# Encoder layer on 8 cores: raw weight pieces, splits, roots and u2 scaling reordered around the first norm

### What is the reference?

```python
mix = jnp.concatenate([_rms_norm(o_a, grp_norm_a), _rms_norm(o_m, grp_norm_b)], axis=-1) @ w_out
x = _layer_norm(alpha * x + g1 * mix, ln1_g, ln1_b)

u2 = _layer_norm(x) * (1 + sc2) + sh2
f = (jax.nn.silu(u2 @ w_gate) * (u2 @ w_up)) @ w_down
return _layer_norm(alpha * x + g2 * f, ln2_g, ln2_b)
```

### What does the change do?

- The raw tiles 8 to 11 trade places in memory: 8 and 9 now lie where weights of the modulation had been, and are loaded once those are used, ahead of the wait for the last pair of heads. Pieces 10 and 11 are loaded right behind piece 7, ahead of the gain and bias of the first norm.
- ScalarE and VectorE split pieces 8 to 11, not 8 and 9 alone, ahead of the first norm; the two that ScalarE copies between the two roots are now 12 and 13.
- The roots of the early group norms run one step sooner on ScalarE.
- ScalarE scales all four pairs of u2's tiles; VectorE had scaled the last two pairs.
- In chunk 0 the passes with u2's high part are issued ahead of those with its low part, and wait for the high part alone. The small matmuls that combine the quarters' moments stand ahead of the second pair of pieces.
- VectorE makes the prompt's u2 ahead of its splits of pieces 16 and 17.

```diff
--- before.py
+++ after.py
@@ -196,7 +196,7 @@
     ring = [[m(f"piece_{s}{r}", [P, D], dt) for s, dt in part_kinds] for r in range(RING // 2)]
     m = region(20, 68)
     ring += [[m(f"piece_{s}{r}", [P, D], dt) for s, dt in part_kinds] for r in range(RING // 2, RING)]
-    raws = [r[0] for r in ring] + [region(a, a + 4)(f"piece_raw{RING + n}", [P, D]) for n, a in enumerate((68, 139, 95, 99))]
+    raws = [r[0] for r in ring] + [region(a, a + 4)(f"piece_raw{RING + n}", [P, D]) for n, a in enumerate((95, 99, 68, 139))]
 
     m = region(95, 111)
     m.at += 8 * K
@@ -738,20 +738,31 @@
                 pe.wait_ge(S["hidden_ready"], c + 1)
                 unit(("hid", c), [tr(hid_s[:, b * P:(b + 1) * P], b * P, P) for b in range(2)])
 
-            def chunk_samples(c, pr, between=None):
+            def chunk_samples(c, pr, between=()):
 
                 if c >= 2 and pr == 0:
                     pe.wait_ge(S["hidden_ready"], c - 1)
                 for a in range(2):
-                    if a and between:
-                        mix_quarters(between)
+                    if between and between[0] == a:
+                        mix_quarters(between[1])
                     n = PIECES_OUT + 4 * c + 2 * pr + a
                     low_made(pe, n)
-                    for jj in range(2):
-                        j = 4 * pr + 2 * a + jj
-                        if c == 0 and jj == 0:
-                            pe.wait_ge(S["u2_lo"], j // 2 + 1)
-                        ins = three(bank[2 + c % 2][:, :], [u2h[:, j, :], u2l[:, j, :]], [x[:, jj * 512:(jj + 1) * 512] for x in ring[n % RING][1:]], j == 0, j == KT - 1)
+                    out = bank[2 + c % 2][:, :]
+                    parts = [[x[:, jj * 512:(jj + 1) * 512] for x in ring[n % RING][1:]] for jj in range(2)]
+                    if c == 0:
+
+                        pair = 2 * pr + a
+                        pe.wait_ge(S["u2_hi"], pair + 1)
+                        for jj in range(2):
+                            for half in range(2):
+                                pe.matmul(out, u2h[:, 2 * pair + jj, :], parts[jj][half], start=pair + jj + half == 0, stop=False)
+                        pe.wait_ge(S["u2_lo"], pair + 1)
+                        for jj in range(2):
+                            ins = pe.matmul(out, u2l[:, 2 * pair + jj, :], parts[jj][0], start=False, stop=pair == 3 and jj == 1)
+                    else:
+                        for jj in range(2):
+                            j = 4 * pr + 2 * a + jj
+                            ins = three(out, [u2h[:, j, :], u2l[:, j, :]], parts[jj], j == 0, j == KT - 1)
                 ins.then_inc(S["out_done" if pr else "st_used"], 1)
 
             def chunk_prompt(c, pr):
@@ -766,10 +777,10 @@
                 ins.then_inc(S["st_pair"], 1)
 
 
-            chunk_samples(0, 0, 1)
-            chunk_samples(0, 1)
+            chunk_samples(0, 0)
+            chunk_samples(0, 1, (0, 1))
             chunk_samples(1, 0)
-            chunk_samples(1, 1, 2)
+            chunk_samples(1, 1, (0, 2))
             pe.wait_ge(S["u2_ready"], 3)
             unit(("u2", 2), [tr(u2_q[:, b * P:(b + 1) * P], b * P, P) for b in range(2)])
             freed(pe, ("u2", 2))
@@ -901,15 +912,19 @@
 
             sp.wait_ge(S["ada_used"], 3 * KT)
             sp.dma_start(xown_q[:, :], i["x_quarters"]).then_inc(S["xown_in"], 16)
+            for n in (RING, RING + 1):
+                load_piece(n)
             sp.wait_ge(S["scored"], NH)
             sp.dma_start(xown[:, :], i["x"][OWN_SLOT]).then_inc(S["xown_in"], 16)
 
             sp.wait_ge(S["pv_done"], PAIRS)
             load_piece(RING - 1)
+            for n in (RING + 2, RING + 3):
+                load_piece(n)
             for v, g in enumerate(("ln1_g", "ln1_b")):
                 sp.dma_start(ln1[:, v, :], i[g][0, :].partition_broadcast(P)).then_inc(S["ln1_in"], 16)
             sp.dma_start(ln1_q[:, :, :], i["ln_quarters"][:, 0:2, :]).then_inc(S["ln1_in"], 16)
-            for n in range(RING, PIECES_OUT + 6):
+            for n in range(RAWS, PIECES_OUT + 6):
                 load_piece(n)
 
             for g in range(3):
@@ -1119,7 +1134,7 @@
                     freed(act, ("o", 5))
                     act.wait_ge(S["mod_sum"], 4)
                     group_squares(GROUPS_EARLY)
-                if n == NORM_STEP:
+                if n == NH:
                     group_roots(GROUPS_EARLY)
                 if n == NORM_STEP + 1:
                     mix_hi(0)
@@ -1129,8 +1144,9 @@
             group_squares([(SAMPLE, 1)])
             group_roots([(SAMPLE, 1)])
             piece_hi(PIECES_OUT - 1)
+            piece_hi(PIECES_OUT)
             mix_hi(1)
-            for n in range(PIECES_OUT, PIECES_OUT + 2):
+            for n in range(PIECES_OUT + 1, PIECES_OUT + 4):
                 piece_hi(n)
 
             def take_part(n_pairs, done, src=bank[4]):
@@ -1150,23 +1166,21 @@
                 root_of(S[done], S[rooted], 1)
                 if n == 0:
                     for m_ in (2, 3):
-                        piece_hi(PIECES_OUT + m_)
+                        piece_hi(PIECES_OUT + 2 + m_)
 
             freed(act, ("mod", 3))
-            src = take(("u2", 0))
             for pair in range(4):
-                tiles = slice(2 * pair, 2 * pair + 2)
-                if pair < 2:
-                    for j in (2 * pair, 2 * pair + 1):
-                        ins = act.activation(u2f[:, j, :], src[:, j * P:(j + 1) * P], ACT.Identity, bias=modt[:, SAMPLE, 2, j:j + 1], scale=modt[:, SAMPLE, 3, j:j + 1])
-                    if pair == 1:
-                        ins.then_inc(t_free[place["u2", 0][0]], 1)
-                        freed(act, ("u2", 0))
-                    else:
-                        link(ins)
-                if pair == 2:
-                    freed(act, ("u2", 1))
+                g, tiles = pair // 2, slice(2 * pair, 2 * pair + 2)
+                src = take(("u2", g))
+                for j in (2 * pair, 2 * pair + 1):
+                    ins = act.activation(u2f[:, j, :], src[:, (j - 4 * g) * P:(j - 4 * g + 1) * P], ACT.Identity, bias=modt[:, SAMPLE, 2, j:j + 1], scale=modt[:, SAMPLE, 3, j:j + 1])
+                if pair % 2:
+                    ins.then_inc(t_free[place["u2", g][0]], 1)
+                    freed(act, ("u2", g))
+                else:
+                    link(ins)
                 act.activation(u2h[:, tiles, :], u2f[:, tiles, :], ACT.Copy).then_inc(S["u2_hi"], 1)
+
             def chunk_first(c):
 
                 act.wait_ge(S["out_done"], c + 1)
@@ -1190,7 +1204,6 @@
                 for n in which:
                     piece_hi(n)
 
-            pieces_hi(12, 13)
             root_quarters(1)
             pieces_hi(14, 15, 16)
             root_quarters(2)
@@ -1512,7 +1525,7 @@
             group_norm(SAMPLE, 1, 4).then_inc(S["mix_ready"], 1)
             piece_lo(PIECES_OUT - 1)
             mix_lo(1)
-            for n in range(PIECES_OUT, PIECES_OUT + 2):
+            for n in range(PIECES_OUT, PIECES_OUT + 4):
                 piece_lo(n)
 
             HALVES = (slice(0, D // 2), slice(D // 2, D))
@@ -1595,23 +1608,17 @@
                 dve.tensor_tensor(u2l[:, tiles, :], u2f[:, tiles, :], u2h[:, tiles, :], ALU.subtract).then_inc(S["u2_lo"], 1)
 
             residual_quarters(1, g1_q[:, :], xown_q[:, :], res_q[:, :])
-            freed(dve, ("mod", 3))
-            src = take(("u2", 1))
-            for j in range(4, KT):
-                ins = dve.tensor_scalar(u2f[:, j, :], src[:, (j - 4) * P:(j - 3) * P], modt[:, SAMPLE, 3, j:j + 1], modt[:, SAMPLE, 2, j:j + 1], ALU.mult, ALU.add)
-            ins.then_inc(free(("u2", 1)), 1)
             split_u2(0)
             moments_quarters(res_q[:, :])
             split_u2(1)
-            piece_lo(PIECES_OUT + 2)
-            split_u2(2)
-            piece_lo(PIECES_OUT + 3)
-            split_u2(3)
             def pieces_lo(*which):
                 for n in which:
                     piece_lo(n)
 
-            pieces_lo(12, 13)
+            piece_lo(12)
+            split_u2(2)
+            split_u2(3)
+            piece_lo(13)
             variance_quarters(1)
             root_quarters(1)
             link(affine_quarters(x1_q[:, :], res_q[:, :], ln1_q))
@@ -1620,7 +1627,7 @@
             variance_quarters(2)
             root_quarters(2)
             dve.tensor_scalar(u2_q[:, :], x1_q[:, :], qlast[:, 0:1], qstd[:, :], ALU.subtract, ALU.mult).then_inc(S["u2_ready"], 1)
-            pieces_lo(16, 17)
+            freed(dve, ("mod", 3))
 
             def chunk_first(c):
                 dve.wait_ge(S["silu_ready"], c + 1)
@@ -1647,6 +1654,7 @@
                 dve.wait_ge(S["gu_pr"], c + 1)
                 dve.tensor_tensor(hid_p[:, tiles, :], silu_p[:, :, :], gu_p[:, 2:4, :], ALU.mult).then_inc(S["hid_pr"], 1)
 
+            pieces_lo(16, 17)
             chunk_first(0)
             pieces_lo(18, 19)
             chunk_second(0)
```

### What does the profiler show before the change?

One profiled execution on the slowest core, in us unless ns is written; L12 is line 12 of the kernel. 1 busy time (PEld: TensorE's weight loads), 2 busy tenths in 40 slices (PEclk: granted clock), 3 DMA queues, 4 the chain that ended last, 5 costly groups with the idle time before them and its releaser, 6 DMA issues.

```text
span 423.5 us, 6269 instructions; the slowest of 8 cores (412.0 to 423.5 us)
## 1 busy us (share of the span) xinstructions
PE 368.9 (87%) x2199; PEld 261.0 (62%) x2199; DVE 291.6 (69%) x523; ACT 216.2 (51%) x453; POOL 59.6 (14%) x154
## 2 busy tenths in 40 slices
PE   0649999998998879999899897788699999999991
PEld 0317674897767555776689773664476567666661
DVE  2739914689848746678666648987687688686627
ACT  2427501795355345665666624446565675575520
POOL 0000000654997410000002020000000000000000
PEclk9968999999999877999999999989989999999998
DMA  6999961670223689963004699904948767778501
GB/s 194 333 316 339 327 230 50 170 253 2 99 101 111 213 275 216 331 241 106 2 1 94 218 254 266 364 36 147 364 141 296 245 219 282 286 214 299 192 2 62
DMA packets 21631, 83.55 MB, mean 197 GB/s; under 512 B 3288, under 2 KB 4056, under 8 KB 18528
## 3 DMA queue, kind: packets, MB, share of 16 engines
q1 hardware_dynamic: 20784, 81.76, 59.1%
q0 software_dynamic: 672, 1.33, 1.3%
q10 hardware_dynamic: 144, 0.07, 0.1%
HBM read 82.47 MB, written 0.67 MB: 196 GB/s over the span
## 4 chain that ended last, share of the span: by engine, by line
PE 59%; DVE 17%; DMA 13%; ACT 5%; issue 3%; SPq 2%; DVEq 0%; ACTq 0%
PE banks L349 11%; PE banks L350 10%; PE banks L351 10%; DMA w_ada<-in_w_ada 8%; PE banks L366 7%; DMA piece_raw<-in_w_gu 5%; PE banks L396 4%; PE banks L765 4%; DVE piece_lo L1472 3%; PE banks L652 2%; PE banks L369 2%; PE banks L568 1%; PE banks L418 1%; PE banks L410 1%; ACT piece_hi L1092 1%
## 5 line engine op out<-in xcount | busy, mean ns | idle before, releaser
L1472 DVE TENSOR_TENSOR piece_lo<-piece_raw,piece_hi 128x1024 fp32r<-128x1024 f32 x74 | 88.4, 1222 | 24.0 <-ACT piece_hi L1092 23.6
L1092 ACT ACTIVATE piece_hi<-piece_raw 128x1024 fp32r<-128x1024 f32 x74 | 75.5, 1054 | 18.4 <-DMA piece_raw<-in_w_gu 9.1
L349 PE MATMUL banks<-piece_hi,u_t_hi 128*128 128x512 f32 x88 | 37.7, 429 | 3.8 <-DVE u_t_lo L1595 2.0
L350 PE MATMUL banks<-piece_lo,u_t_hi 128*128 128x512 f32 x88 | 35.3, 401 | 0.0
L351 PE MATMUL banks<-piece_hi,u_t_lo 128*128 128x512 f32 x88 | 35.2, 400 | 0.0
L396 PE MATMUL banks<-w_ada,silu_c 128*32 128x512 f32 x192 | 27.9, 663 | 5.3 <-DMA w_ada<-in_w_ada 5.3
L1080 ACT ACTIVATE probs_t_hi<-banks 128x512 fp32r<-128x512 f32 (+1 forms) x36 | 19.2, 572 | 25.9 <-PE banks L366 25.9
L1432 DVE TENSOR_REDUCE neg_max<-banks 128x1 f32<-128x1024 f32 (+1 forms) x20 | 21.2, 1062 | 13.3 <-PE banks L351 6.7
L366 PE MATMUL banks<-ident,x_tile 128*128 128x128 f32 x80 | 12.2, 294 | 15.8 <-DVE x_tile L1243 13.5
L349 PEld LDWEIGHTS banks<-piece_hi,u_t_hi 128*128 128x128 f32 x88 | 17.1, 194 | 14.0 <-DVE hidden L1629 5.0
L956 ACT ACTIVATE x_hat_t_hi<-banks 128x512 fp32r<-128x512 f32 x20 | 11.0, 594 | 25.7 <-PE banks L366 25.7
(11 more groups left out here) (275 smaller groups left out, 857.9 us busy)
## 6 DMA issues: line engine op xcount, KB each, us to landing
w_ada<-in_w_ada SPq DMA_DIRECT2D x24, 1024.0 KB, 7.6
piece_raw<-in_w_gu SPq DMA_DIRECT2D x44, 512.0 KB, 7.8
piece_raw<-in_w_down SPq DMA_DIRECT2D x22, 512.0 KB, 5.9
x_tile<-in_x SPq DMA_DIRECT2D x10, 512.0 KB, 6.9
w_in_raw<-in_w_in SPq DMA_DIRECT2D x8, 592.0 KB, 20.2
piece_raw<-in_w_out SPq DMA_DIRECT2D x8, 512.0 KB, 9.7
b_ada_rows<-in_b_ada SPq DMA_DIRECT2D x4, 256.0 KB, 10.9
gate<-mod_rows POOLq DMA_DIRECT2D x2, 512.0 KB, 9.0
```

Source lines behind the costliest of these rows:

```text
L349: pe.matmul(out, a[0], b[0], start=start, stop=False)
L350: pe.matmul(out, a[0], b[1], start=False, stop=False)
L1092: act.activation(ring[n % RING][1][:, :], raws[n % RAWS][:, :], ACT.Copy).then_inc(S["w_hi"], 1)
L1472: dve.tensor_tensor(lo[:, :], raw[:, :], hi[:, :], ALU.subtract).then_inc(S["w_lo"], 1)
```

### What were the times without the change?

| | before |
|---|---|
| median of 3 runs | 425.83 us (424.7 to 426.45) |
| the profiled execution | 425.29 us |
| its span, slowest core (core 5) | 423.5 us |
| spans of the 8 cores | 412.0 to 423.5 us |
| PE busy | 368.9 us (87%) |
| DVE busy | 291.6 us (69%) |
| ACT busy | 216.2 us (51%) |

### Faster or slower?

Run time went down by 1.4%.

The changed kernel takes 419.82 us in the median of 4 runs (418.77 to 422.84), against 425.96 us of 4 runs of the kernel before (424.70 to 426.45). The ratio is 0.9855, with a 95% interval of 0.9809 to 0.9902: 6.1 us faster. In some executions of these kernels the cores of one die show a lower clock and the time is some per cent longer; all medians and ratios here are of the other executions. The profiled execution took 419.61 us; its slowest core, core 3, has a span of 417.8 us, against 423.5 us of core 5 before.

What follows compares the result with a forecast made beforehand. Around the first norm, a chain through VectorE and ScalarE was taken as the bound, with TensorE waiting. Gains of 2.9 + 1 + 3 = 6.9 us, less about half a microsecond, gave 419.4 us, range 415.5 to 424.0.

Steps and rivals of the forecast that it cites:

- Roots a step sooner: ScalarE's roots ahead of the first norm: about 1 of TensorE's 1.60 us wait saved, table load mostly in ScalarE's idle time.
- The residual 2.9 us sooner: VectorE ahead of the first norm: four splits from about 249.7 to 254.5 us, so residual starts about 2.9 us sooner.
- The forecast's own way to the other side: First norm 3 us later than forecast: late gain and bias, pieces 12 and 13 holding ScalarE, later pieces awaiting DMA; 427 us.
- three waits: TensorE behind the norm: waits of 1.99, 1.76 and 1.59 us, at chunk 0, pieces 14/15 and the prompt, shrink; 3 us together.
- The start of chunk 0: Behind the norm: chunk 0 starts on u2's high part, about 1 us sooner, out of a wait of 1.99 us.
- the wait ahead of the prompt's matmuls: TensorE behind the norm: the prompt's u2 ahead of two splits takes away most of 1.59 us; next loads released sooner.
- Kept to the end: From 320 us on: TensorE busy 94.91 of 103.00 us at clock 0.98, so gains ahead of it last to the end.
- loads that collide: About half a microsecond taken off: pieces 10 and 11 stand ahead of the first norm's gain and bias, which VectorE awaits.

### Why the time was forecast rightly, and which of its terms were not

**The main cause.** The kernel got 6.1 us faster (ratio 0.9855, interval 0.9809 to 0.9902) because VectorE and ScalarE, which hold TensorE up around the norms, do nearly the same work in a better order (TensorE is busy 368.6 us, and was 368.9). Read on all eight cores, the largest part is the stretch from the first gate and up matmul to the prompt's first one, 16.9 us before and 13.4 after on every core: 3.5 us. It has two halves. With only the changes ahead of the norm, so two splits fewer behind it, the stretch took 14.9 us on the five cores whose TensorE kept its full clock; with only the reordering behind the norm it took 15.2 on six such cores. Of the latter, making the prompt's u2 ahead of two splits is 1.4 us: with that alone undone the stretch was 14.8 us on every core. The first gate and up matmul itself comes 1.0 us sooner behind the norm, and the attention's end comes 1.0 us sooner as the roots are taken a step earlier. Neither part suffices: alone they gave ratios of 0.9948 and 0.9953.

**Roots a step sooner: forecast 1 us, measured 1.0.** The stretch from the last row maximum (VectorE's, of the last attention head) to the request of weight piece 7 went from 13.3 to 12.3 us on all cores, and it was 12.3 in each of the other kernels that had the roots moved, and 13.3 in the one that had not. The reason given holds: the table load fell into a time when ScalarE had waited for TensorE, and TensorE's wait behind it shrank from 1.60 to 0.57 us.

**The residual 2.9 us sooner: this step failed.** The forecast had VectorE start the first residual 2.9 us sooner. It came 0.66 us sooner on the slowest cores. In the median of the cores the stage from the request of piece 7 (the last of the output projection) to the residual fell from 15.5 to 14.9 us in one execution of the changed kernel, and was 15.8 in another, so that no gain is shown. The forecast said that with pieces 8 and 9 landed early the four splits would fit where VectorE had idled. They do, in 4.62 us without a gap. What it missed are three things. First, on the four cores that were ahead of the others before, the residual had already started 13.6 to 14.7 us after the request of piece 7, and with four splits the four cores ahead took 13.8 to 14.2: at most 0.9 us was to be had there, and the 2.9 us were read off the slowest core alone. Second, on the cores that are behind, the place where the two loads went was not free. In the 4 us up to 240 us, ahead of piece 7's request, and the next 4 us, around it, the slowest core's DMA engines were busy 0.66 and 0.50 before, and 0.86 and 1.08 after (the last but one column, busy share of the DMA engines; the first two of these rows are of the kernel before, the others of the changed one, whose second also holds the first of pieces 10 and 11):

```profile
236.00:240.00 4.00, 3.54 (x31) 3.57 (x32) 3.77 (x8) 2.28 (x5) 0.00 (x0) 1.00 0.66 242
240.00:244.00 4.00, 3.50 (x19) 2.81 (x18) 1.91 (x3) 1.76 (x3) 0.00 (x0) 1.00 0.50 129
```

```profile
236.00:240.00 4.00, 3.43 (x30) 3.26 (x30) 3.75 (x10) 1.64 (x3) 0.00 (x0) 1.00 0.86 219
240.00:244.00 4.00, 3.51 (x21) 2.91 (x20) 2.61 (x3) 2.58 (x4) 0.00 (x0) 1.00 1.08 337
```

Piece 7 then was copied up to 9.4 us after its request instead of 5.3 to 5.9, and the copy of piece 8, which now stood ahead of that of the second half of mix (the normed attention output), added almost 1 us. With 8 and 9 requested behind piece 7, and mix's copy first, piece 7 was copied 5.4 to 5.9 us after its request on every core and mix's low part came 8.6 us after it, as before the change. The Trainium skill, in "DMA: Bandwidth & Descriptors", section "Queues, rings and completion order", says that a DMA engine takes the descriptors of a ring in their order; by that, what is requested ahead of a tile delays it and what is requested behind it does not, and the runs agree, with 9.4 us against 5.9.

Third, TensorE waits for mix's low part too. On core 6 of the changed kernel it waited 3.04 us, its passes of the output projection then took 0.63 us each instead of 0.39 at a granted clock of 0.52 (the third number from the end of the first row), and VectorE waited 1.14 us for them:

```profile
252.00:256.00 4.00, 3.22 (x8) 2.55 (x9) 3.97 (x4) 2.77 (x3) 2.53 (x5) 0.52 1.05 329
```

```profile
258.40 0.69 DVE L1542 TENSOR_TENSOR residual<-banks,gate 128x512 f32<-128x512 f32 x1 [1.14 <-PE banks L351]
```

**The early loads are still needed.** With pieces 8 and 9 requested behind piece 7 the residual started 20.4 us after that request instead of 14.9, and the time went back to 428.0 against 428.6 us of the kernel before: nearly the whole gain was lost. The forecast's own way to the other side, the norm's gain and bias landing late behind the pieces, is what happened there: VectorE waited 6.02 us for them on the slowest core. In the changed kernel's slowest core they landed at 255.67 us, while the last split still ran until 256.8, so they cost nothing there. In a second execution of the same kernel four cores waited for them, for 0.30, 0.34, 1.04 and 2.49 us: the start of the residual came 0.18 us behind their landing. So the forecast was right to take something off for this, though its price of 427 us for the worst case is not added up from its rows.

**Behind the norm: forecast 3 us for three waits, measured 4.5.** The start of chunk 0 (the first gate and up matmul) was forecast 1 us sooner and came 1.0 sooner, 3.6 instead of 4.6 us behind the second aggregate, VectorE's last step of the second norm's moments. The order of its passes, which begin on u2's high part, is enough for this: with VectorE scaling half of u2 again the start stayed 3.6 us behind the aggregate on the five cores at full clock. For the rest 2 us were forecast and 3.5 measured. The step that was mis-sized is the wait ahead of the prompt's matmuls. The forecast took 1.59 us for it, from the one core whose TensorE ran at the lower clock just ahead of it, so that slow matmuls filled 1 us of the wait; on the other seven cores it was 2.62 or 2.63 us. With it the waits of that stretch are 1.76, 0.18 and 2.63 us before on a core at full clock, and 0.28 and 1.04 after: 3.25 of the 3.5 us. The experiments give 2.0 us for the two splits moved ahead of the norm and 1.4 us for the prompt's u2 ahead of two others. Moving the scaling to ScalarE, which took 1.37 us off VectorE, was worth nothing on the five cores at full clock. On the three others the stretch was 1.4 to 1.6 us longer, as TensorE's passes there ran at a granted clock of 0.50 for some 6 us around chunk 0's start.

**Kept to the end: right.** From the prompt's matmuls to a core's end it takes 131.7 us before and 130.8 after in the median, and on the slowest cores 135.2 and 134.8. On four cores a further gain came with it: behind the wait of 2.62 us the prompt's 32 matmuls had taken 5.34 us, at a granted clock of 0.68, and behind 1.04 us they took 3.64. The forecast did not have this; as the slowest cores of both profiles took 3.64 us, it is not shown what it is worth in the time. The wait for the next raw pieces of gate and up is still on the chain, 10.11 us before and 9.63 after, but those loads are requested when the prompt's matmuls free their tiles, so they moved with them.

**The sum.** Forecast were 2.9 + 1 + 3 less 0.5 for loads that collide, 6.4 us; read on eight cores it is 0.6 + 1.0 + 4.5, 6.1 us. The total was met by luck: a term 2.3 us too large stood beside one 1.5 us too small, and the half microsecond for collisions was meant for the gain and bias, not for piece 7. That the stages add up to just the 6.1 us of the time is chance as well: with the residual of the second execution they give 5.2 us, and with the 0.9 us of the last stretch 7.0.

**Two cores, one memory.** Of each pair of neighbours (0 and 1, 2 and 3, and so on) one core was ahead and one behind, in the profile before and in that after: behind were 1, 2, 5 and 7 before and 1, 3, 4 and 6 after. The Trainium skill says in "HBM Reference", section "Specifications (TRN2)", that two cores share a domain's bandwidth. That fits the pairs, and the slow copies of piece 7, 7.9 us and more after its request, in the cores behind alone; no run here had one core of a pair silent, so it is not shown.

### What carries over to other kernels?

A stage's gain is to be read on every core, not on the slowest alone: what a core behind the others waits for may be no wait at all on those ahead, and a term that came from one core's row was more than four times too large here. The same holds for a wait of TensorE: read the granted clock just ahead of it, as slow matmuls can fill a wait that is 1 us longer on the other cores, and compare only cores at the same clock. When a load is moved into an idle time of the DMA engines, ask which small urgent transfer is requested next, and put into the free time no more than it holds.

### What did the runs show of the hardware that was not expected?

A tile of 512 KB, requested on a queue with four such tiles 7 to 13 us ahead of it and four right behind it, had landed in time for ScalarE, which copied it 5.4 to 5.9 us after its request on every core. With six ahead and two behind it was copied 5.4 to 10.0 us after it: the two loads moved out of its way were worth up to 4 us, and put behind it they cost it nothing.

What a stretch at a lower clock costs depends on the waits behind it. Before the change it cost next to nothing, as VectorE held the chain: on the slowest core TensorE's passes of piece 15 took 0.63 us instead of 0.39, soon behind the wait of 1.76 us; the granted clock there was 0.57 of full speed, so mostly the lower level of 1.2 GHz (the column behind POOL, busy time in stretches of the kernel before):

```profile
280.00:283.00 3.00, 1.37 (x6) 1.15 (x7) 2.67 (x4) 1.11 (x2) 0.00 (x0) 1.00 0.00 0
283.00:287.00 4.00, 3.71 (x12) 2.62 (x10) 2.93 (x7) 2.74 (x4) 0.00 (x0) 0.57 0.00 0
```

Yet that core took 17.1 us from chunk 0 to the prompt's matmuls, and the other seven took 16.9 to 17.0, three of them at a granted clock of 1.00 over the stretch and four at 0.90. With those waits gone or shorter the same clock was felt: with only the changes ahead of the norm, with only those behind it, and with VectorE scaling half of u2 again, eight cores had 0.85 to 0.90 there, and they took 1.4 to 1.7 us more than the others of their kernel.

Behind a shorter wait the clock also stayed up. Where TensorE had waited 2.4 to 2.6 us ahead of the prompt's 32 matmuls, they took 5.34 us at a granted clock of 0.68 on 13 of 23 cores; where it had waited 1.04 or 1.05 us, they took 3.64 us on all 40.
